# The sum of squares in eight layer norms: the eighth tile moves from GpSimd's chain of adds to a second accumulating matmul

## What was changed

GpSimd adds seven of the squared tiles in six adds, and signals after the sixth. TensorE multiplies `hs` with the matrix of ones as before but leaves the accumulation open; it then waits for all eight squares, multiplies the eighth squared tile with the same matrix into the same bank, and signals `ln_var` after that second matmul. This is done in all eight norms.

```diff
             def variance(n, N):
 
                 pe.wait_ge(S("sq_sum"), n + 1)
-                pe.matmul(misc[0][:, 0:N], C("ones"), hs[:, 0:N], start=True, stop=True).then_inc(S("ln_var"), 1)
+                pe.matmul(misc[0][:, 0:N], C("ones"), hs[:, 0:N], start=True, stop=False)
+                pe.wait_ge(S("ln_sq"), KT * (n + 1))
+                pe.matmul(misc[0][:, 0:N], C("ones"), sq[:, LAST_ORDER[n][KT - 1], 0:N], start=False, stop=True).then_inc(S("ln_var"), 1)
...
             def squares(n, N):
 
                 order = LAST_ORDER[n]
-                for j in range(1, KT):
+                for j in range(1, KT - 1):
                     pool.wait_ge(S("ln_sq"), KT * n + j + 1)
                     if j > 1:
-                        pool.wait_ge(S("sq_added"), 7 * n + j - 1)
+                        pool.wait_ge(S("sq_added"), 6 * n + j - 1)
                     G.tensor_tensor(hs[:, 0:N], (sq[:, order[0]] if j == 1 else hs)[:, 0:N], sq[:, order[j], 0:N], ALU.add).then_inc(S("sq_added"), 1)
-                pool.wait_ge(S("sq_added"), 7 * n + 7)
+                pool.wait_ge(S("sq_added"), 6 * n + 6)
                 pool.sem_inc(S("sq_sum"), 1)
                 pool.wait_ge(S("ln_rstd"), n + 1)
```

## The computation

```python
def layer_norm(x, g, b):
    xf = x.astype(jnp.float32)
    mu = jnp.mean(xf, axis=-1, keepdims=True)
    var = jnp.mean(jnp.square(xf - mu), axis=-1, keepdims=True)
    y = (xf - mu) * lax.rsqrt(var + LN_EPS) * g.astype(jnp.float32) + b.astype(jnp.float32)
    return y.astype(x.dtype)
...
        h = layer_norm(ALPHA * h + mix, ln_mix_g[i], ln_mix_b[i])
        h = layer_norm(ALPHA * h + conv_ffn(h, ffn_w_up[i], ffn_conv[i], ffn_w_down[i]),
                       ln_ffn_g[i], ln_ffn_b[i])
...
        x = layer_norm_2(DEEPNORM_ALPHA * x + mix, ln1_g[i], ln1_b[i])
        x = layer_norm_2(DEEPNORM_ALPHA * x + swiglu(x, ffn_w1[i], ffn_w3[i], ffn_w2[i]), ln2_g[i], ln2_b[i])
        x = x + jax.nn.sigmoid(x @ ple_w_gate[i] + ple_b_gate[i]) * (p[i] @ ple_w_proj[i])
```

## Baseline

| | before |
|---|---|
| median of 3 runs | 1428.86 us (1427.92 to 1429.13) |
| the profiled execution | 1428.52 us, span 1426.7 us |
| PE (TensorE matmul) busy | 1400.3 us (98%) |
| DVE (VectorE) busy | 1024.2 us (72%) |
| ACT (ScalarE) busy | 933.0 us (65%) |
| POOL (GpSimd) busy | 384.5 us (27%) |
| granted TensorE clock | 1.00 |

### Its profile

One profiled execution on the slowest core, in us unless ns is written; L12 is line 12 of the kernel. 1 busy time (PEld: TensorE's weight loads), 2 busy tenths in 40 slices (PEclk: granted clock), 3 DMA queues, 4 the chain that ended last, 5 costly groups with the idle time before them and its releaser, 6 DMA issues.

```text
span 1426.7 us, 30780 instructions
## 1 busy us (share of the span) xinstructions
PE 1400.3 (98%) x11088; PEld 1345.2 (94%) x11088; DVE 1024.2 (72%) x1653; ACT 933.0 (65%) x1569; POOL 384.5 (27%) x384
## 2 busy tenths in 40 slices
PE   9999999999999999999999999999999999999998
PEld 7899889999999999999998789999999969999998
DVE  6867766888749978887588857665478775766557
ACT  5633437655976476558867757557778787655866
POOL 4343002332306313333052124212034301421203
PEclk9999999999999999999999999999999999999999
DMA  6533214555664554556645135555645614655662
GB/s 216 176 104 96 68 37 159 171 171 178 194 192 146 167 186 158 178 170 187 206 151 189 60 104 182 185 178 172 201 158 163 215 52 134 192 183 185 187 195 91
DMA packets 62728, 226.04 MB, mean 158 GB/s; under 512 B 6960, under 2 KB 8240, under 8 KB 62640
## 3 DMA queue, kind: packets, MB, share of 16 engines
q1 hardware_dynamic: 61776, 221.87, 49.4%
q10 hardware_dynamic: 864, 3.01, 0.6%
HBM read 223.80 MB, written 1.05 MB: 158 GB/s over the span
## 4 chain that ended last, share of the span: by engine, by line
PE 67%; DVE 19%; issue 6%; ACT 5%; DMA 1%; POOL 1%; DVEq 1%; SPq 0%; ACTq 0%
PE bank L414 17%; PE bank L415 17%; PE bank L416 17%; DVE w_lo L1732 8%; DVE cv L2127 2%; PE bank L459 1%; DVE tu L1783 1%; DVE x_lo L1760 1%; ACT w_hi L1114 1%; PE bank L448 1%; DVE tg L1783 1%; PE bank L452 1%; PE bank L869 1%; PE bank L871 1%; PE bank L870 1%
## 5 line engine op out<-in xcount | busy, mean ns | idle before, releaser
L414 PE MATMUL bank<-x_hi,w_hi 128*128 128x258 f32 (+5 forms) x2096 | 602.2, 287 | 6.7 <-DVE w_lo L1732 3.8
L416 PE MATMUL bank<-x_hi,w_lo 128*128 128x258 f32 (+5 forms) x2096 | 594.0, 283 | 0.0
L415 PE MATMUL bank<-x_lo,w_hi 128*128 128x258 f32 (+5 forms) x2096 | 593.4, 283 | 0.0
L414 PEld LDWEIGHTS bank<-x_hi,w_hi 128*128 128x128 f32 x2096 | 395.5, 189 | 16.6 <-issue 13.1
L1732 DVE TENSOR_TENSOR w_lo<-raw,w_hi 128x1024 fp32r<-128x1024 f32 x295 | 375.7, 1289 | 48.5 <-ACT w_hi L1114 33.6
L1114 ACT ACTIVATE w_hi<-raw 128x1024 fp32r<-128x1024 f32 x299 | 313.0, 1052 | 127.9 <-PE bank L416 104.9
L415 PEld LDWEIGHTS bank<-x_lo,w_hi 128*128 128x128 f32 x2096 | 396.1, 189 | 0.4
L416 PEld LDWEIGHTS bank<-x_hi,w_lo 128*128 128x128 f32 x2096 | 395.9, 189 | 0.0
L1730 DVE SCALAR_TENSOR_TENSOR w_lo<-raw,negmean,w_hi 128x1024 fp32r<-128x1024 f32 x120 | 157.0, 1311 | 145.1 <-ACT w_hi L1112 143.8
L416 PE MATMUL bank<-a_hi,w_lo 128*128 (+2 forms) x704 | 198.1, 281 | 0.0
L415 PE MATMUL bank<-a_lo,w_hi 128*128 (+2 forms) x704 | 197.9, 281 | 0.0
(11 more groups left out here) (453 smaller groups left out, 2222.6 us busy)
## 6 DMA issues: line engine op xcount, KB each, us to landing
raw<-w SPq DMA_DIRECT2D x419, 512.0 KB, 3.7
h<-h SPq DMA_DIRECT2D x2, 544.0 KB, 6.0
out<-h SPq DMA_DIRECT2D x8, 128.0 KB, 1.9
T<-cs ACTq DMA_DIRECT2D x1, 960.0 KB, 6.2
con_b<-cb ACTq DMA_DIRECT2D x1, 712.0 KB, 3.9
smx<-pin ACTq DMA_DIRECT2D x1, 512.0 KB, 4.8
con_g<-ca ACTq DMA_DIRECT2D x1, 421.5 KB, 6.8
prm<-par ACTq DMA_DIRECT2D x1, 202.0 KB, 4.8
```

The lines of the kernel that those rows point to most:

```text
L414: pe.matmul(o, wh, xh, start=first, stop=False)
L415: pe.matmul(o, wh, xl, start=False, stop=False)
L416: return pe.matmul(o, wl, xh, start=False, stop=last)
```

## Expected

The prediction took TensorE to bound the kernel around the norms: 1428.86 us before, plus 3.4 for eight second matmuls, less about 0.5 taken up by waits for VectorE's splitting, about 1431.8 us, range 1429.4 to 1433.0.

## Timing with the edit

The kernel needs nearly the same time, 0.25% more.

The changed kernel takes 1431.44 us (median of 12 runs, 1430.93 to 1432.30) and the kernel before, in the runs beside it, 1427.89 us (12 runs, 1427.59 to 1429.13): 3.55 us more, a ratio of 1.0025 with a 95% interval of 1.0016 to 1.0033.

What follows compares the result with a forecast made beforehand.

Steps and rivals of the forecast that it cites:

- the likeliest case: Whole kernel: 1431.8 us, at the bound of slower; chance 0.50 of slower by over 0.2%.
- GpSimd's last add is not on the path: First norm: the add ends 1.06 us before TensorE's matmul with ones; a sum ready some 0.8 us earlier is not read earlier.
- The matmul costs 0.43 us, 3.4 us in eight norms: Each norm: a second plain float32 matmul with ones, two pieces, adds 0.43 us on TensorE's path, 3.4 us in eight.
- TensorE's own time is what each norm pays: Around the norms: TensorE, busy 98% of the span, bounds the kernel, so the added matmuls cost 3.4 us.
- About 0.5 us is taken up by TensorE's waits for VectorE: Where TensorE would wait anyway for VectorE to split the next weights, some delay is absorbed: about 0.5 us off.
- the strongest rival: Stages behind the norms, paced by VectorE's splitting, absorb most of 3.4 us: about 1429.3 us; chance of within 0.2%: 0.45.
- The scale comes later as well: In six norms ScalarE waits for the matmul's result, so the scale comes as much later; no separate cost given.
- the forecast step: Whole kernel: the predicted net slowdown over the 1428.86 us reference, 3.4 us added less about 0.5 us, 2.9 us.

## Afterwards

### Why the prediction was right, and where its path was not

The measured 1431.44 us lies in the predicted range of 1429.4 to 1433.0 us, 0.36 us under the likeliest case, 1431.8. The main cause is the second plain float32 matmul: with GpSimd's six adds and the added wait kept and that matmul alone left out, the kernel took 1428.18 us against 1428.22 us before; with the matmul alone added, and GpSimd's seven adds kept, it took 3.55 us more than before, as the change did.

- *GpSimd's last add is not on the path.* Right. The prediction read it from GpSimd's end 1.06 us ahead of TensorE's matmul with ones at the first norm, and from TensorE not standing idle there. With six adds and one matmul the time is that of before, at a ratio of 1.0000 (0.9991 to 1.0009).
- *The matmul costs 0.43 us, 3.4 us in eight norms.* Right in size. The profiled executions show 0.34 to 0.47 us more in the stage behind each norm, 3.2 us together; the runs show 3.55 us.
- *TensorE's own time is what each norm pays, since TensorE is 98% busy around the norms.* Right behind norms 5 to 8 only; this is the step that failed. One more matmul with ones behind the one that signals ScalarE holds TensorE as long but leaves the scale (`rstd`, which ScalarE works out from the sum) in time: it cost 1.67 us, with 0.40 to 0.50 us in each stage behind norms 5 to 8 and no more than 0.02 behind norms 1 to 4. With three such matmuls, 1.3 us of TensorE's time were free behind each of the first four norms. There the next stage is paced through the scale: with no work added and the signal given four matmuls later, the kernel took 1.91 us more, and in the trace all of it came behind norms 1 to 4. The two halves (1.67 and 1.91) make 3.58 us, against the measured 3.55; that they meet so closely is luck, since each has an interval of some 1.3 us to either side and the signal came 0.47 to 0.50 us later, not 0.43. The share of 98% could not tell this: before the change TensorE stood idle for 1.4 to 4.0 us in each of the stages behind norms 1 to 4, and for 1.0 to 4.6 us in those behind norms 5 to 8. In the change the second matmul comes ahead of the signal, so it takes TensorE's time and, in all norms but the sixth and eighth, delays the scale at once; each norm pays by the one that paces it.
- *About 0.5 us is taken up by TensorE's waits for VectorE.* Wrong, and no row gave the figure; nothing was taken up that the runs can show. The waits are there, and behind the first four norms they do take up TensorE's delay, but what VectorE and GpSimd do in those stages starts from the scale and was as late as TensorE: behind the second norm GpSimd's multiplies by the scale begin 1.65 us after the first matmul with ones starts in the kernel before, and 2.08 us after it in the changed kernel, 0.43 later. This is also why the strongest rival (those stages take up most of the delay, 1429.3 us) did not come true, though its mechanism is real there: with the extra matmul behind the signal it shows.
- *The scale comes later as well.* It was named and then not priced. ScalarE's waits for the matmul with ones, 5.6 us in six norms before, said how often it waited for TensorE, not what that wait costs; the chain of waits of the kernel before would have said so: behind each of norms 1 to 4 it goes from the matmul with ones to ScalarE's logarithm (behind the second norm on into eight multiplies on GpSimd, 8.30 us), and behind norms 5 to 8 into TensorE's next matmul.

The 0.5 us that was taken off and the reference time (1428.86 us in the first three runs, 1427.89 us in twelve) were off in opposite directions: the forecast step was 2.9 us and the measured one 3.55, and the reference that was 0.97 us too high hid that. That the time came within 0.36 us is in part luck.

### What to carry to other kernels

Here, work taken from an engine that finishes ahead of its reader saved nothing, and moved to an engine in the chain it cost its full length, 0.43 us a time. Before a cost is called TensorE's, follow the chain from the instruction in question in each stage: a matmul ahead of a signal costs both its time and the signal's delay, and which of the two is paid can change from stage to stage. One run with the extra work behind the signal and one with the signal later but no extra work tell the two apart. In the second, check in each stage that the reader really starts later: where it was busy with something else, nothing is tested.

### What the runs showed of the hardware that was not expected

- A TensorE that is 98% busy by its records had 1.3 us free behind each of four norms: with three more matmuls there the time from one sum of squares to the next changed by -0.16 to 0.03 us. TensorE's busy time in those stages rose by only 0.58 to 0.89 us, where behind the other four norms it rose by 1.27 to 1.30; so records of 0.28 us for matmuls that start 0.12 us apart cover part of the idle time. The Trainium skill, in "Perfetto Trace Analysis", section "Identifying the Most-Contended Engine", says that matmul busy time is no good measure of how close a kernel is to the limit, because pipelined instructions look smaller in the trace. This case's traces agree that the share misleads, but here the records look longer than the matmuls cost.
- A plain float32 matmul of 256 to 262 columns costs 0.43 to 0.46 us in the chain, where one of the fp32r matmuls beside it costs 0.12 to 0.13 us. The Trainium skill, in "FP8 and Floating Point Precision", section "TensorE Precision Notes", speaks of four passes for true float32; 0.43 over 0.12 is 3.6, not far from that, while the trace shows two pieces and no passes.
